# One queue or two for the experts' weights: moving the down weights' transfers from SyncE to ScalarE in a mixture-of-experts loop

## Chip, cores and metric

The kernel runs on one core of a Trainium2 chip. The metric is the device time of one execution in microseconds (us). A change is compared with the kernel before on the same chip.

## The reference, cut to what matters

One inference step of a decoder layer: attention and gating, cross-attention to a memory, then a mixture of experts over 256 prompt rows and 64 sample rows of width 2048. The change touches the mixture of experts alone:

```python
act = silu(einsum('nd,edf->nef', xf, w_gate)) * einsum('nd,edf->nef', xf, w_up)
act = act * comb[..., None]              # two experts of a group chosen for each row
y = einsum('nef,efd->nd', act, w_down)   # 16 experts, d = 2048, f = 512, float32
```

Each expert has a gate, an up and a down matrix of 4 MB each (2048 x 512 or 512 x 2048 in float32).

## The kernel before

The layer runs in stages, each a block in which every engine has its own program and the engines meet through semaphores. The stage of the change is the loop over **turns** near the end (lines 1777 to 1907). The router has sorted the chosen (row, expert) pairs into turns of 64 rows, each with one expert. `experts` holds the expert of each turn and `pairs` half the number of turns, both known only at run time; in this input there are 18 turns for 16 experts, so that two turns use the expert of the turn before.

In a turn:

- GpSimd (POOL) gathers the 64 rows of a turn from the scratch tensor `hn` into `rows_in` with an indirect DMA (L1817), a turn ahead.
- TensorE (PE) transposes them (L1844), VectorE (DVE) scales them into `hT_e` (L1893).
- TensorE multiplies by the gate and up weights `w_g` and `w_u` in four quarters (L1854, L1855; the two matmuls of a pair run side by side on the two halves of the output partitions). Then it transposes the next turn's rows (`turn_rows`, L1857), for which it waits for the gather.
- ScalarE (ACT) takes the silu (L1880), VectorE multiplies it in (L1900), TensorE transposes the result (L1862), and ScalarE copies it to `actT` (L1882).
- TensorE multiplies by the down weights `w_d` in four quarters (L1871).
- ScalarE copies one half of the result from PSUM to `y` (L1885), VectorE the other (L1906). When both are there, GpSimd scatters the two halves to the scratch tensor `moe_y` with two indirect DMAs (L1832). The rows' gather for the turn after next waits until both scatters have landed (L1825), and is issued after them on the same engine.

The weights have one buffer of 4 MB for each of the three matrices, loaded in quarters of 1 MB: four transfers into `w_g`, four into `w_u`, four into `w_d`. A quarter of the next turn's weights may be loaded when TensorE has used that quarter. `expert_loads` gives the transfers in the order gate and up quarter by quarter (entries 0 to 3, one semaphore for each pair), then down (entries 4 to 7). All of them are issued by SyncE (SP) on its own queue (L1805 to L1808), with the condition that the expert differs from the turn before; where it doesn't, the transfer moves nothing and the semaphore is counted up all the same. The first expert's twelve transfers are issued in the stage before, by the helper at L309.

The engine that issues a DMA fixes its queue: SyncE's transfers are on the profile's q1, ScalarE's on q10, GpSimd's on q0.

Of the kernel before, what the change touches and what calls it, by code (L numbers as in the profile page):

```python
# [53 lines left out]
NE = 16  # L54
# [8 lines left out]
TURNS_MAX = NE + 2 * (SEQ + NS) // NS  # L63
# [81 lines left out]
def trunk(nc, A, out, scratch, const_at):  # L145
    top = ExitStack()
    with top:
        def sb(scope, name, shape, dt=F32):
            return scope.enter_context(nc.sbuf_tensor(name, shape, dt))
# [3 lines left out]
        def sem(name, keep=False):  # L153
            handle = nc.alloc_semaphore(name=name)
            (kept_sems if keep else phase_sems).append(handle)
            return handle
# [11 lines left out]
        pool_passed = sem("pool_passed", True)  # L168

        n_const = sum(n for _, n in const_at.values())  # L170
        const = sb(top, "const", [P, n_const])

# [17 lines left out]
        with nc.Block() as block:  # L190
            @block.sync
            def _(sp):
                sp.dma_start(const[:, :], A["const"]).then_inc(const_loaded, 16)
                for dst, src in ((gain_attn, "g_attn_norm"), (gain_src, "g_mem_src"), (gain_mem, "g_mem_norm"),
                                 (gain_moe, "g_moe_norm")):
                    sp.dma_start(dst[:, :], A[src][0].rearrange("(p c) -> p c", c=KC)).then_inc(const_loaded, 16)
                sp.dma_start(gain_mix[0:64, :], A["g_nsa_out"][0].rearrange("(p c) -> p c", c=KC)).then_inc(const_loaded, 16)
                sp.dma_start(gain_mix[64:128, :], A["g_sgu_out"][0].rearrange("(p c) -> p c", c=KC)).then_inc(const_loaded, 16)
                sp.wait_ge(const_loaded, 16 * 7)
# [23 lines left out]
        def norm_transpose(tag, tiles, segs, stores=(), ahead=(), last=()):  # L223
# [8 lines left out]
            with ExitStack() as scope:  # L232
# [6 lines left out]
                @block.scalar  # L239
                def _(act):  # L240
                    for i, (src, _, _, loaded) in enumerate(tiles):
                        if loaded:
                            act.wait_ge(*loaded)
                        for j, (a, b) in enumerate(segs):
                            k = i * ns + j
                            if k:
                                act.wait_ge(squared, k)
                            act.activation(junk, src[:, a:b], ACT.Square,
                                           accum_out=ms[:, k:k + 1]).then_inc(squared, 1)
                    act.wait_ge(scaled, 1)  # L250
                    act.activation(ms[:, :], ms[:, :], ACT.Sqrt).then_inc(rooted, 1)
# [59 lines left out]
        def transpose_jobs(tag, jobs, loads=(), after=None):  # L311
# [6 lines left out]
            with nc.Block() as block:  # L318
# [5 lines left out]
                @block.tensor  # L324
                def _(pe):
                    if loads:
                        pe.wait_ge(loaded, 16 * len(loads))
                    if after:
                        pe.wait_ge(*after)
                    for n, (blocks, _) in enumerate(jobs):  # L330
                        b = n % 4
                        if n >= 4:
                            pe.wait_ge(copied[n % 2], n // 2 - 1)
                        for rows, cols, off, src in blocks:
                            mm = pe.transpose(bank[b][0:cols, off:off + rows], src, ident[0:rows, 0:rows])
                        mm.then_inc(turned[n % 2], 1)
# [1261 lines left out]
        pairs = sb(top, "pairs", [1, 1], I32)  # L1598
        experts = sb(top, "experts", [1, TURNS_MAX + 2], I32)
# [5 lines left out]
        gu_loaded, gu_used, d_loaded, d_used = ([sem(f"e_{n}{q}") for q in range(4)] for n in ("gu_loaded", "gu_used", "d_loaded", "d_used"))  # L1605

        def expert_loads(e):

            g = A["w_exp_gate"][0, bass.ds(e, 1)].rearrange("o (p c) f -> (o p) c f", c=KC)
            up = A["w_exp_up"][0, bass.ds(e, 1)].rearrange("o (p c) f -> (o p) c f", c=KC)  # L1610
            d = A["w_exp_down"][0, bass.ds(e, 1)].rearrange("o (p c) n -> (o p) c n", c=4)
            quarters = []
            for q in range(4):
                cs = slice(4 * q, 4 * q + 4)
                quarters.append((gu_used[q], [(w_g[:, cs, :], g[:, cs, :], gu_loaded[q]), (w_u[:, cs, :], up[:, cs, :], gu_loaded[q])]))
            return quarters + [(d_used[q], [(w_d[:, q, :], d[:, q, :], d_loaded[q])]) for q in range(4)]
# [160 lines left out]
        with ExitStack() as scope:  # L1777
# [8 lines left out]
                sem("e_" + n) for n in ("pe_passed", "slot_ready", "h_turned", "h_copied", "silu_ready", "act_ready", "a_turned", "a_copied",  # L1786
                                        "y_copied_a", "y_copied_d", "y_stored"))
            gathered = [sem(f"e_gathered{v}") for v in range(2)]
            UP = slice(NS, P)

            def turns(eng, body):
                n = eng.value_load(pairs[0:1, 0:1], min_val=NE // 2, max_val=TURNS_MAX // 2)
                with eng.Fori(0, n) as i:
                    for u in range(2):
                        body(i * 2 + u, u, i)

            with nc.Block() as block:
                @block.sync
                def _(sp):

                    n = sp.value_load(pairs[0:1, 0:1], min_val=NE // 2, max_val=TURNS_MAX // 2)
                    with sp.Fori(1, n * 2) as turn:
                        e = sp.value_load(experts[0:1, bass.ds(turn, 1)], min_val=0, max_val=NE - 1)
                        before = sp.value_load(experts[0:1, bass.ds(turn - 1, 1)], min_val=0, max_val=NE - 1)
                        for used, loads in expert_loads(e):  # L1805
                            sp.wait_ge(used, turn)
                            for dst, src, loaded in loads:
                                sp.dma_start(dst, src, cond=(e > before)).then_inc(loaded, 16)  # L1808
# [29 lines left out]
                def _(pe):  # L1838
# [10 lines left out]
                    def step(turn, u, i):  # L1849
                        pe.wait_ge(h_copied, turn * 2 + 2)  # L1850
                        for q in range(4):
                            pe.wait_ge(gu_loaded[q], turn * 32 + 32)
                            for c in range(4 * q, 4 * q + 4):
                                pe.matmul(bank[4 + u][0:NS, :], hT[:, u, c, :], w_g[:, c, :], start=(c == 0), stop=(c == KC - 1))  # L1854
                                mm = pe.matmul(bank[4 + u][UP, :], hT[:, u, c, :], w_u[:, c, :], start=(c == 0), stop=(c == KC - 1))  # L1855
                            mm.then_inc(gu_used[q], 1)
# [4 lines left out]
                        for k in range(4):  # L1861
                            mm = pe.transpose(bank[6][:, k * NS:k * NS + NS], act_w[UP, k:FF:4], ident[UP, UP])  # L1862
                        mm.then_inc(a_turned, 1)
# [10 lines left out]

                @block.scalar
                def _(act):
                    def step(turn, u, i):
                        act.wait_ge(gu_used[3], turn + 1)
                        act.wait_ge(act_ready, turn)
                        act.activation(gate[UP, :], bank[4 + u][0:NS, :], ACT.Silu).then_inc(silu_ready, 1)  # L1880
                        act.wait_ge(a_turned, turn + 1)
                        act.copy(actT[:, :, :], bank[6][:, 0:4 * NS].rearrange("p (k r) -> p k r", k=4)).then_inc(a_copied, 1)  # L1882
                        act.wait_ge(d_used[3], turn + 1)
                        act.wait_ge(y_stored, turn * 32)
                        act.copy(y[:, u, 0, :], bank[2 * u]).then_inc(y_copied_a, 1)  # L1885
                    turns(act, step)

                @block.vector
                def _(dve):
# [8 lines left out]
                    def step(turn, u, i):  # L1898
                        dve.wait_ge(silu_ready, turn + 1)
                        dve.scalar_tensor_tensor(out=act_w[UP, :], in0=bank[4 + u][UP, :],  # L1900
                                                 scalar=row_w[UP, bass.ds(turn, 1)], in1=gate[UP, :],
                                                 op0=ALU.mult, op1=ALU.mult).then_inc(act_ready, 1)
# [98 lines left out]
```

## Time and profile before

| | us |
|---|---|
| median of 3 runs | 2178.8 |
| lowest and highest | 2172.47 and 2181.87 |
| the profiled execution, its own time | 2173.51 |
| its span in the trace | 2171.4 |
| the loop over turns in the trace, first gate matmul to last copy of `y` | 1550.6 to 2124.5 |

The profile is of one execution. TensorE is busy 79% of the span, VectorE 19%, ScalarE 13%, GpSimd 3%. Times in the trace are counted from the span's start. PEclk is TensorE's granted clock as a share of full speed. A name with a q behind the engine (SPq, ACTq) is an instruction of its sequencer, such as the issue of a DMA. In a row of the timeline stand the start, the duration, the engine, the line, the operation, output<-input, the shape, the number of instructions that the row merges, and in brackets the idle time before it with what ended it.

### The profile page before, as it was taken

To read this page: it belongs to the slowest core of one execution; us is meant where nothing else is said; L and a number is where in the kernel's file an instruction comes from. 1 tells how busy PE (TensorE), PEld (TensorE's weight loads), DVE (VectorE), ACT (ScalarE), POOL (GpSimd) and SP (SyncE) were. 2 spreads that over 40 slices of the span, in tenths; PEclk is the share of its full clock that TensorE was granted. 3 is DMA by queue.
4 is the path that set the end of the run, shared out by engine and by line. 5 is a ranking of instruction groups with operands and counts; after the bars stand their busy time and mean duration, and the time that the engine had idled before them with its cause. 6 is when DMAs were issued, how large, how long until landed. Compare 5 with 4: busy or idle time off the path is not lost. (4 is left out here: it accounts for less than half of the span.)

```text
span 2171.4 us, 18914 instructions
## 1 busy us (share of the span) xinstructions
PE 1713.8 (79%) x7209; PEld 961.2 (44%) x7209; DVE 410.9 (19%) x828; ACT 283.2 (13%) x561; POOL 73.4 (3%) x96
## 2 busy tenths in 40 slices
PE   4699999937997588889769967786577878788781
PEld 2254444435555355677644435755323323233230
DVE  1110000031222343333340023112200000010104
ACT  1100000042221122222210011001000000000001
POOL 0000000000000000000000000000010010011010
PEclk9899999967997699855579979686687888798885
DMA  5354424043310445100052260027499699969984
GB/s 223 121 205 185 152 80 155 8 148 119 116 49 1 145 125 154 51 1 0 10 204 78 77 232 0 1 78 263 164 402 395 251 394 407 395 247 409 391 321 167
DMA packets 112001, 375.76 MB, mean 173 GB/s; under 512 B 18750, under 2 KB 46310, under 8 KB 82162
## 3 DMA queue, kind: packets, MB, share of 16 engines
q1 hardware_dynamic: 106258, 334.87, 40.8%
q0 software_dynamic: 5552, 31.99, 4.5%
q10 hardware_dynamic: 144, 8.26, 0.9%
q8 instruction: 31, 0.51, 0.1%
q14 instruction: 16, 0.13, 0.0%
HBM read 386.21 MB, written 26.49 MB: 190 GB/s over the span
## 5 line engine op out<-in xcount | busy, mean ns | idle before, releaser
L402 PE MATMUL bank<-w_in,hT 128*128 128x512 f32 (+1 forms) x640 | 259.1, 566 | 3.3 <-PEq L232 3.3
L1854 PE MATMUL bank<-w_g,hT_e 128*64 128x512 f32 x576 | 252.5, 597 | 0.9 <-DVE hT_e L1893 0.9
L1855 PE MATMUL bank<-w_u,hT_e 128*64 128x512 f32 x576 | 252.5, 597 | 0.0
L402 PEld LDWEIGHTS bank<-w_in,hT 128*128 128x128 f32 x640 | 117.2, 193 | 141.3 <-issue 141.3
L1871 PE MATMUL bank<-w_d,actT 128*64 128x512 f32 x576 | 166.1, 741 | 9.7 <-ACT actT L1882 9.7
L1854 PEld LDWEIGHTS bank<-w_g,hT_e 128*64 128x64 f32 x576 | 79.4, 138 | 167.3 <-issue 167.3
L747 PE MATMUL bank<-subT,w 128*128 128x504 f32 (+1 forms) x320 | 132.6, 545 | 0.0
L1844 PE MATMUL bank<-const,rows_in 64*128 64x64 f32 x304 | 38.0, 310 | 106.7 <-DMA rows_in<-scratch_hn,slot 106.7
L402 PE MATMUL bank<-w_out,mixT 128*128 128x512 f32 x256 | 112.4, 600 | 3.3 <-PEq L232 3.3
L1871 PEld LDWEIGHTS bank<-w_d,actT 128*64 128x64 f32 x576 | 48.8, 171 | 114.5 <-issue 114.5
L1844 PEld LDWEIGHTS bank<-const,rows_in 64*128 64x128 f32 x304 | 35.1, 201 | 122.1 <-issue 122.1
L1855 PEld LDWEIGHTS bank<-w_u,hT_e 128*64 128x64 f32 x576 | 79.4, 138 | 0.0
L402 PEld LDWEIGHTS bank<-w_out,mixT 128*128 128x128 f32 x256 | 49.0, 193 | 64.8 <-issue 64.8
L747 PEld LDWEIGHTS bank<-subT,w 128*128 128x128 f32 x320 | 55.4, 206 | 32.3 <-issue 31.6
L406 PE MATMUL bank<-w_in,hT 128*64 128x256 f32 (+1 forms) x640 | 67.8, 371 | 0.0
L446 DVE COPY Z<-bank 128x512 f32 (+2 forms) x10 | 6.4, 643 | 316.5 <-PE bank L402 316.5
L1900 DVE SCALAR_TENSOR_TENSOR act_w<-bank,row_w,gate 64x512 f32<-64x512 f32 x18 | 13.6, 757 | 249.8 <-ACT gate L1880 249.8
L402 PE MATMUL bank<-w_mem,hmT 128*128 128x512 f32 x128 | 55.2, 593 | 1.9 <-PEq L232 1.9
L406 PEld LDWEIGHTS bank<-w_in,hT 128*64 128x64 f32 x640 | 44.1, 146 | 26.4 <-issue 6.8
L736 PEld LDWEIGHTS bank<-const,rawg 128*128 128x128 f32 (+1 forms) x320 | 38.5, 146 | 35.6 <-issue 34.7
L1464 PE MATMUL bank<-hT_mem,w_q 128*128 128x384 f32 x128 | 44.4, 512 | 10.4 <-PEq L232 10.4
L1061 PE MATMUL bank<-v_in,pT 128*128 128x256 f32 x192 | 45.6, 387 | 7.3 <-ACT pT L1099 7.3
(353 smaller groups left out, 1856.5 us busy)
## 6 DMA issues: line engine op xcount, KB each, us to landing
w_g<-in_w_exp_gate SPq DMA_DIRECT2D x72, 1024.0 KB
w_u<-in_w_exp_up SPq DMA_DIRECT2D x72, 1024.0 KB
w_d<-in_w_exp_down SPq DMA_DIRECT2D x72, 1024.0 KB
w_in<-in_w_in SPq DMA_DIRECT2D x9, 4096.0 KB, 13.1
w_out<-in_w_out SPq DMA_DIRECT2D x4, 4096.0 KB
k_in<-in_cache_sel_k SPq DMA_DIRECT2D x64, 128.0 KB
v_in<-in_cache_sel_v SPq DMA_DIRECT2D x64, 128.0 KB, 2.3
w_mem<-in_w_mem_k SPq DMA_DIRECT2D x1, 4096.0 KB
```

The source lines that it names most:

```text
L402: mm = pe.matmul(bank[4 * u + r][:, 0:width], hT[:, c, r * P:(r + 1) * P], wbuf[u][:, c, 0:width], start=(c == 0), stop=(c == chunks - 1))
L406: mm = pe.matmul(bank[4 * u + r][64 * h:64 * h + 64, 0:width // 2], hT[:, c, r * P:r * P + NS], wbuf[u][:, c, h * (width // 2):(h + 1) * ( ...
L446: dve.tensor_copy(dst(r), bank[4 * u + r][:, 0:width]).then_inc(copied[u], 1)
L736: mm = pe.transpose(bank[q % 4][:, g * n:g * n + n], rawg[0:n, q // 4, a:a + P], ident[0:n, 0:n])
L747: mm = pe.matmul(bank[4 + u][:, 0:heads * nk], w1[:, u, 8 * r + q, :], x[:, :, r:r + nk], start=(q == 0 and r == 0), stop=(q == 7 and r == 1))
L1061: mm = pe.matmul(bank[3][:, 256:256 + KVW], p, v, start=(n == 0), stop=(n == len(terms) - 1))
L1464: mm = pe.matmul(bank[h][:, 0:TILES * P], w_q[:, c, h * MD:(h + 1) * MD], hT[:, c, :], start=(c == 0), stop=(c == KC - 1))
L1844: mm = pe.transpose(bank[6 + h][:, k * NS:k * NS + NS], rows_in[:, u, 8 * h + k:D:KC], ident[0:NS, 0:NS])
L1854: pe.matmul(bank[4 + u][0:NS, :], hT[:, u, c, :], w_g[:, c, :], start=(c == 0), stop=(c == KC - 1))
L1855: mm = pe.matmul(bank[4 + u][UP, :], hT[:, u, c, :], w_u[:, c, :], start=(c == 0), stop=(c == KC - 1))
L1871: mm = pe.matmul(bank[2 * u + n // 2][lane, :], actT[:, q, :], w_d[:, q, 512 * n:512 * n + 512], start=(q == 0), stop=(q == 3))
L1900: dve.scalar_tensor_tensor(out=act_w[UP, :], in0=bank[4 + u][UP, :], scalar=row_w[UP, bass.ds(turn, 1)], in1=gate[UP, :], op0=ALU.mult, op ...
```

## The change

The down weights' transfers leave SyncE's program. ScalarE issues them on its own queue, each after TensorE has used that quarter, between its copy of `actT` and its copy of `y`. For that ScalarE reads the turn's and the next turn's expert from `experts`. Its wait for the fourth down quarter, which stood there before, is now the last of four. One turn of transfers more than before is issued (for the turn after the last), and at the end of the loop ScalarE waits until all down transfers have been counted.

```diff
+            act_passed = sem("e_act_passed")
...
-                        for used, loads in expert_loads(e):
+                        for used, loads in expert_loads(e)[0:4]:
                             sp.wait_ge(used, turn)
                             for dst, src, loaded in loads:
                                 sp.dma_start(dst, src, cond=(e > before)).then_inc(loaded, 16)
...
                 def _(act):
+                    expert_of = lambda turn: act.value_load(experts[0:1, bass.ds(turn, 1)], min_val=0, max_val=NE - 1)
+                    act_total = act.value_load(pairs[0:1, 0:1], min_val=NE // 2, max_val=TURNS_MAX // 2) * 2
+
                     def step(turn, u, i):
...
                         act.copy(actT[:, :, :], bank[6][:, 0:4 * NS].rearrange("p (k r) -> p k r", k=4)).then_inc(a_copied, 1)
-                        act.wait_ge(d_used[3], turn + 1)
+                        e, previous = expert_of(turn + 1), expert_of(turn)
+                        for q, (used, loads) in enumerate(expert_loads(e)[4:8]):
+                            act.wait_ge(used, turn + 1)
+                            for dst, src, loaded in loads:
+                                act.dma_start(dst, src, cond=(e > previous)).then_inc(loaded, 16)
                         act.wait_ge(y_stored, turn * 32)
                         act.copy(y[:, u, 0, :], bank[2 * u]).then_inc(y_copied_a, 1)
                     turns(act, step)
+                    for q in range(4):
+                        act.wait_ge(d_loaded[q], act_total * 16 + 16)
+                        act.sem_inc(act_passed, 1)
```

How the instructions stand on ScalarE, in one turn of the loop (`gate` is the silu's output, `actT` the transposed activations, `y` the result that is scattered). Before:

```order
L1880 ACTIVATE gate<-bank_2 64x512
L1882 COPY actT<-bank_3 128x256
L1884 REGISTER_ALU
L1885 COPY y<-bank_0 128x512
L1878 REGISTER_ALU
```

And in the changed kernel, whose lines are numbered a few higher, from the second of two register reads that follow the copy of `actT` (TENSOR_LOAD reads a value into a register, ISA stands for register work, assertions and waits):

```order
L1878 TENSOR_LOAD experts
L1878 ISA x2
L1891 ISA
L1891 DMA w_d<-in_w_exp_down 128x2048
L1891 ISA
L1891 DMA w_d<-in_w_exp_down 128x2048
L1891 ISA
L1891 DMA w_d<-in_w_exp_down 128x2048
L1891 ISA
L1891 DMA w_d<-in_w_exp_down 128x2048
L1892 REGISTER_ALU
L1893 COPY y<-bank_0 128x512
```

Two register reads and four DMA issues now stand ahead of the copy of `y`, the fourth issue directly before it.

On SyncE the end of a turn's transfers, before:

```order
L1808 DMA w_g<-in_w_exp_gate 128x2048
L1808 DMA w_u<-in_w_exp_up 128x2048
L1808 DMA w_d<-in_w_exp_down 128x2048 x4
L1802 ISA
L1802 COMPARE_AND_BRANCH
```

And in the changed kernel:

```order
L1809 DMA w_g<-in_w_exp_gate 128x2048
L1809 DMA w_u<-in_w_exp_up 128x2048
L1803 ISA
L1803 COMPARE_AND_BRANCH
L1798 UNCONDITIONAL_BRANCH
```

SyncE goes from the last up quarter directly to the next turn; its eight gate and up transfers keep their order and their waits.

## Rows read from the trace of the kernel before

**Rows 1.** What TensorE waits for in the loop (page's part 5; waits, 1560 to 2130).

```profile
L1854 PE MATMUL bank<-w_g,hT_e 128*64 128x512 f32 x576 | 252.5, 597 | 0.9 <-DVE hT_e L1893 0.9
PE bank L1844 <- DMA rows_in<-scratch_hn,slot: 98.6, 17, 7.6
```

**Rows 2.** Windows: engines' busy us, PEclk, DMA share, GB/s; two stretches and a gather.

```profile
1711.00:1914.00 203.00, 161.60 (x730) 60.26 (x728) 17.00 (x24) 13.13 (x21) 19.27 (x25) 0.84 1.01 398
...
1627.00:1632.00 5.00, 0.00 (x0) 0.00 (x0) 0.00 (x0) 0.00 (x0) 0.00 (x0) 0.51 1.03 233
1603.00:1613.00 10.00, 10.00 (x40) 3.08 (x38) 0.69 (x1) 1.61 (x2) 0.07 (x1) 0.82 1.01 420
```

**Rows 3.** Timeline across one turn's end, from the last down issue to the next turn's.

```profile
1611.29 0.33 SPq L1808 DMA_DIRECT2D w_d<-in_w_exp_down  x1
1611.38 0.59 ACT L1885 COPY y<-bank 128x512 f32<-128x512 f32 x1 [9.69 <-PE bank L1871]
1611.39 0.69 DVE L1906 COPY y<-bank 128x512 f32<-128x512 f32 x1 [10.09 <-PE bank L1871]
...
1612.93 1.01 POOL L1832 DMA_INDIRECT scratch_moe_y<-y,slot  x1 [23.01 <-DVE y L1906]
...
1614.24 0.99 POOL L1832 DMA_INDIRECT scratch_moe_y<-y,slot  x1 [0.30 <-issue]
...
1621.77 0.18 POOL L1814 COPY slot<-rows_at 128x3 int32 x1 [6.54 <-DMA scratch_moe_y<-y,slot]
...
1622.78 0.94 POOL L1817 DMA_INDIRECT rows_in<-scratch_hn,slot  x1 [0.82 <-POOL slot L1814]
...
1632.60 2.00 PE L1844 MATMUL bank<-const,rows_in 64*128 64x64 f32 x16 [7.61 <-DMA rows_in<-scratch_hn,slot]
...
1635.34 0.37 ACT L1882 COPY actT<-bank 128x256 f32<-128x256 f32 x1 [9.72 <-PE bank L1862]
...
1639.56 6.14 SPq L1808 DMA_DIRECT2D w_d<-in_w_exp_down  x4
```

**Rows 4.** SyncE's issues: three turns' downs that load, one pair that doesn't.

```profile
1672.52 6.73 SPq L1808 DMA_DIRECT2D w_d<-in_w_exp_down  x4
1682.64 0.10 SPq L1808 DMA_DIRECT2D w_g<-in_w_exp_gate  x1
...
1897.90 6.68 SPq L1808 DMA_DIRECT2D w_d<-in_w_exp_down  x4
...
2088.96 6.72 SPq L1808 DMA_DIRECT2D w_d<-in_w_exp_down  x4
```

**Rows 5.** Windows of 1 us at which the DMA engines run dry (DMA share, GB/s last).

```profile
1690.00:1691.00 1.00, 1.00 (x8) 0.29 (x6) 0.00 (x0) 0.00 (x0) 0.58 (x1) 1.00 0.38 156
...
1916.00:1917.00 1.00, 1.00 (x8) 0.37 (x6) 0.00 (x0) 0.00 (x0) 0.79 (x1) 1.00 0.06 25
...
2105.00:2106.00 1.00, 1.00 (x8) 0.42 (x6) 0.00 (x0) 0.00 (x0) 0.18 (x1) 1.00 0.32 131
```

**Rows 6.** Scatter and gather with no weights queued: timeline of GpSimd and TensorE.

```profile
1690.42 0.94 POOL L1817 DMA_INDIRECT rows_in<-scratch_hn,slot  x1 [0.82 <-POOL slot L1814]
...
1710.58 0.99 POOL L1832 DMA_INDIRECT scratch_moe_y<-y,slot  x1 [0.30 <-issue]
1714.90 0.18 POOL L1814 COPY slot<-rows_at 128x3 int32 x1 [3.33 <-DMA scratch_moe_y<-y,slot]
...
1695.69 2.00 PE L1844 MATMUL bank<-const,rows_in 64*128 64x64 f32 x16 [3.08 <-DMA rows_in<-scratch_hn,slot]
```

**Rows 7.** DMA queues in 1617 to 1621 (a scatter): packets, MB, share of 16 engines.

```profile
q1 hardware_dynamic: 188, 1.39, 82.8%
q0 software_dynamic: 159, 0.31, 20.1%
```

**Rows 8.** A DMA issue on ScalarE, elsewhere in the kernel (timeline).

```profile
134.34 1.32 ACTq L502 DMA_DIRECT2D out_win_k_s<-in_cache_win_k  x1
```

**Rows 9.** SyncE's read of an expert's number (line 1803; ns min/median/max).

```profile
L1803 SPq TENSOR_LOAD <-experts x17: 263/269/282, 1541.9 to 2062.5; - x17
```

## The prediction

> **What bounds the kernel now.** I read in this order: which engine TensorE waits for in the loop, how full the DMA engines are, one turn's end as a timeline, and then the same steps in a turn without loads.
>
> TensorE never waits for weights. Ahead of its 576 gate matmuls it idles 0.9 us in all, and ahead of the transposes of gathered rows 98.6 us in 17 waits [rows 1]. So the loop goes round a chain that holds no weight transfer: copy of `y`, scatter, gather, transposes, silu product, down matmuls, copy of `y`. The timeline prices it [rows 3]. Both copies of `y` begin at 1611.4 and end at 1611.97 (ScalarE) and 1612.08 (VectorE). The scatters are issued at 1612.93 and 1614.24, and their landing lets the next step begin at 1621.77. The gather goes out at 1622.78 and its rows reach TensorE at 1632.60, after 7.6 us of idleness.
>
> The DMA engines are the second bound and sit close behind. From 1711 to 1914, six turns that load, their share is 1.01 at 398 GB/s [rows 2]. It is contention with weights that makes scatter and gather slow. With weights queued, the second scatter takes 7.5 us from issue to the step after it (1614.24 to 1621.77) and the gather 9.8 us (1622.78 to 1632.60) [rows 3]; with none queued, 4.3 us (1710.58 to 1714.90) and 5.3 us (1690.42 to 1695.69) [rows 6]. One full weight queue thus costs the scatter 3.2 us and the gather 4.5 us.
>
> How much is queued? A quarter of one matrix is 1.049 MB, and weights alone move at 420 GB/s [rows 2], so 2.5 us each and 10.0 us for four downs. Three stretches of loading turns end in the trace, each when the next turn needs no new expert (the issue at 1682.64 lasts 0.10 us instead of 0.33 and moves nothing [rows 4]) or at the loop's end. The last turn's first down is issued at 1672.52, 1897.90 and 2088.96 [rows 4], and the engines run dry at about 1690.4, 1916.1 and 2105.3 [rows 5]. Between lie 17.9, 18.2 and 16.3 us. Less 10.0 us for the downs and 0.8 us for the scatter (20.1% of 4 us [rows 7]), 7.1, 7.4 and 5.5 us of gate and up transfers were still ahead when the first down was issued. I call that the backlog: in one queue it delays the downs, which are needed only at the next down matmuls, some 30 us after their first issue, and nothing else.
>
> **SyncE's side: nothing.** It loses four issues per turn of some 0.33 us. They were on nobody's path: it issues each as its quarter is used, and the 15 sets of 12 MB and their release times stay as they are. No gain is booked.
>
> **ScalarE's reads: nothing.** After the copy of `actT` (ends 1635.71 [rows 3]) it reads two experts, 0.27 us each as SyncE does it [rows 9], with register work between, say 1.2 us in all. The first down quarter is released later: SyncE issues it at 1639.56 [rows 3], 3.9 us after that copy's end. The cover is TensorE's first quarter; without it each turn would pay the 1.2 us.
>
> **ScalarE's fourth issue: +0.4 us per loading turn.** It stands directly before the copy of `y`, and takes 0.33 us on SyncE [rows 3]. With a wait and register work I take 0.5 us; VectorE's copy ends 0.1 us later than ScalarE's today, which leaves 0.4 us before GpSimd may scatter. Behind it queue the scatter, the gather and TensorE. The bounds are 0.2 us (issue overlapped with the wait for the bank) and 1.3 us (the first issue on ScalarE's queue in this kernel took 1.32 us [rows 8]). I take the near end, since that row is a DRAM-to-DRAM copy of 4 MB and the SyncE row is this very transfer. Where the issue moves nothing it costs 0.1 us.
>
> **Third queue at the scatter: up to +2.5 us per loading turn.** Today q0, the scatter's, meets one full queue. In 1617 to 1621 q0 has 159 packets, q1 188 [rows 7]: they take turns. A scatter pair is 128 data packets, 8 on each engine. With downs on q10 each may have to let a second weight packet of 8 KB pass, 0.31 us at 420 GB/s over 16 engines: 8 x 0.31 = 2.5 us. The bounds are 0 (the engines don't divide time so) and 3.2 us (the measured cost of a first queue). Will both queues be full then? Four down issues take 6.14 us from the first's start to the fourth's end and the fourth lasts 0.33 us [rows 3], so the first stands 5.8 us ahead of the fourth, here at 1605.5. The scatters go out 7.4 and 8.7 us after it (1612.93 and 1614.24). With 7 us of backlog and 10 us of downs sharing equally, both still are. The gather goes out 17.3 us after the first down, when the downs are about through; I book nothing for it and up to 4.5 us as bound.
>
> The Trainium skill (DMA: Bandwidth & Descriptors, Queues, rings and completion order) says that each DMA engine goes round the queues that have work, a packet at a time. By that rule the full 2.5 us would fall due whenever both weight queues hold work, as in the count above; rows 7 agree for two queues, and no row shows three.
>
> **Why this can't add up to 15 x 2.9 us.** The DMA work is unchanged, and the engines are never idle in a loading stretch. A longer chain gives them time to work the backlog off, and without backlog the downs are gone before the scatter. The stretch can grow only by the backlog that is no longer there at its end. I let 2.5 us remain: at 1.5 us, backlog and downs (11.5 us) are done as the scatter's packets begin to move and contention is nil; near 4 us it is whole. Then the three stretches grow by (7.1 + 7.4 + 5.5) - 3 x 2.5 = 12.5 us. This takes in ScalarE's 0.4 us: the stretches hold 4, 6 and 5 turns that load, with 3, 5 and 4 turn ends between them, and at up to 2.9 us each these are enough to eat 3 to 5 us.
>
> **The three light turns: -2 us.** After each stretch comes a turn that loads nothing. There the chain alone counts: +0.4 us each from the down issued before it. Its scatter, though, meets 4 us less of queue; of the 3.2 us that a full queue costs I take a third, -1 us each. Together about -2 us.
>
> **Sum.** 12.5 - 2 = +10.5 us. The profiled execution took 2173.5 us (span 2171.4 and 2.1 us around it), 5.3 us under the median of 2178.8. So 2184 us against it, and 2189 us in a run like the median: +0.5%. That 0.5%, 11 us, is about what a measurement of this kernel can tell from no change.
>
> **Rivals.**
>
> *Nothing to see (about 2181).* The downs are through before the scatter's packets move, or the engines serve both weight queues as if they were one. For it: the downs get half the engines from the start instead of waiting for the backlog. Against it: equal sharing leaves downs at 7 to 9 us. Left is the chain's 0.4 us, of which the light turns show all and the loading turns part: +1 to +4 us. The Trainium skill (same page, Issuing engines are not separate DMA queues) holds that issuing from several engines saves sequencer time alone. By that rule the change would be worth 0, since SyncE's time is on no path; the full share in rows 2 agrees.
>
> *ScalarE pays much more (about 2203).* The fourth issue costs 1.3 us as in rows 8. Then the chain is 1.2 us longer in 15 turns, 18 us, and this is chain time, which a worked-off backlog doesn't give back. With about half of the backlog's 12.5 us, +24 us. If the gather meets three queues too, two or three turns add 4.5 us each, up to 2213. It decides from about 0.8 us per issue on. Against it: 0.33 us for the same transfer [rows 3].
>
> *Faster (about 2167).* Backlog falls so low that the engines run dry before the scatter, which then costs 4.3 us instead of 7.5. The place is the seven microseconds after the downs' first issue. For this the engines must get through more per turn, say because two weight queues keep them at 420 GB/s where a gather now brings them to 233 for 5 us [rows 2], worth up to 2.2 us per turn. It decides when the backlog at the first down falls to 0. At 3.2 us in four of the 15 turns it is -12 us. Against it: the share is 1.03 during the gather, so there is no idle time to fill.
>
> **Chances.** My forecast 0.44, half of it on either side of +0.5%; nothing to see 0.23; ScalarE dear or gather hit 0.23; faster 0.10. So faster by over 0.5% 0.10, within 0.5% 0.45, slower by over 0.5% 0.45. The two likeliest cases alone span 2176 to 2196. The range goes from 2172 (the faster case half true) to 2212 (1.3 us per issue, and the gather hit).
>
> **What would show it.** Right: the copy of `y` on ScalarE begins about 0.5 us after VectorE's instead of with it; the time from the first down issue to the engines running dry shrinks from 18 us to 13 or 14 at a stretch's end; in the first loading turns the second scatter takes 9 to 10 us instead of 7.5, later ones about 8; the gather stays at 9.8; q10 carries 63 more MB (15 x 4 x 1.049) and q1 as many fewer; still no wait for weights. Wrong: TensorE waiting for a gate or up quarter (they lose half the engines while downs are queued; today they are in at 1672.52 + 7.1 = 1679.6, about when the gate matmuls begin), an issue on ScalarE of 0.8 us or more, a gather above 11 us, or a scatter at 7.5 us with backlog unchanged, which would mean that a third queue costs nothing.

## Result and profile after

The change costs time. After it, the median is 2202.78 us of 4 runs (2197.12 to 2208.57), against 2180.34 us of the kernel before on the same chip (4 runs): ratio 1.0117, 95% interval 1.0087 to 1.0148. The medians are 22.4 us apart, the ratio makes it 25 us. A second comparison (below) gave 1.0125, 1.0104 to 1.0145. I had forecast 2189.0 us, range 2172 to 2212, with slower and within 0.5% equally likely: the range held, the size was short by half or more.

The profiled execution took 2200.7 us, span 2198.9, 27.5 us more than the span before. First its line for the gate matmuls and the waits of 1560 to 2150 (total us, times, longest), to be read against [rows 1].

```profile
L1855 PE MATMUL bank<-w_g,hT_e 128*64 128x512 f32 x576 | 252.3, 596 | 0.9 <-DVE hT_e L1904 0.9
```

```profile
PE bank L1845 <- DMA rows_in<-scratch_hn,slot: 127.4, 17, 10.6
```

TensorE still never waits for weights (0.9 us). Its waits for gathered rows grew from 98.6 to 127.4 us: all of the loss passes this one wait, and none of it is a late weight. Next the two queues over the whole span.

```profile
q1 hardware_dynamic: 97618, 271.95, 33.5%
q10 hardware_dynamic: 8784, 71.18, 8.3%
```

63 MB moved from q1 to q10, as the change says. Now the end of the turn that [rows 3] shows, in the timeline of the kernel after.

```profile
1610.59 3.78 ACTq L1891 DMA_DIRECT2D w_d<-in_w_exp_down  x3
1613.90 0.69 DVE L1917 COPY y<-bank 128x512 f32<-128x512 f32 x1 [9.99 <-PE bank L1872]
1614.48 0.58 ACT L1893 COPY y<-bank 128x512 f32<-128x512 f32 x1 [10.19 <-PE bank L1872]
1615.95 1.00 POOL L1833 DMA_INDIRECT scratch_moe_y<-y,slot  x1 [24.04 <-ACT y L1893]
1617.26 0.99 POOL L1833 DMA_INDIRECT scratch_moe_y<-y,slot  x1 [0.30 <-issue]
...
1626.34 0.18 POOL L1815 COPY slot<-rows_at 128x3 int32 x1 [8.09 <-DMA scratch_moe_y<-y,slot]
1627.34 0.94 POOL L1818 DMA_INDIRECT rows_in<-scratch_hn,slot  x1 [0.82 <-POOL slot L1815]
...
1637.16 2.00 PE L1845 MATMUL bank<-const,rows_in 64*128 64x64 f32 x16 [9.66 <-DMA rows_in<-scratch_hn,slot]
```

Read three distances. ScalarE's copy of `y` starts 0.58 us after VectorE's, where both started together. The first scatter is issued 2.05 us after VectorE's copy begins, where it was 1.54, and what released it is now ScalarE. From the second scatter's issue to the copy of `slot` it is 9.08 us, where it was 7.53. The gather is the same here, 9.82 us. Between, these are the queues (packets, MB, share) in 1614 to 1620, and in 1620 to 1624:

```profile
q10 hardware_dynamic: 348, 2.52, 101.0%
```

```profile
q1 hardware_dynamic: 102, 0.84, 49.7%
q10 hardware_dynamic: 84, 0.57, 33.8%
q0 software_dynamic: 131, 0.29, 18.4%
```

No gate or up transfer is left when the two scatters are issued, here and in every loaded turn but the first; q1 fills again with the next turn's quarters, which SyncE issues from 1617.53, and then the scatter meets both.

The loop from the first copy of `y` to the eighteenth grew by 27.5 us. Summed over its 17 turns in the two timelines, that is +8.1 us from VectorE's copy to the first scatter, +14.4 us from the second scatter to the copy of `slot`, +6.4 us from gather to TensorE, and -1.5 us in the rest. One place was in none of my terms: the turn after a light one. In the kernel before, the second scatter there is issued at 1710.58 and the next step comes at 1714.90 [rows 6]; SyncE's first gate issue stands between them:

```profile
1711.37 0.35 SPq L1808 DMA_DIRECT2D w_g<-in_w_exp_gate  x1
```

And the kernel after, in the same turn:

```profile
1715.37 0.99 POOL L1833 DMA_INDIRECT scratch_moe_y<-y,slot  x1 [0.30 <-issue]
1722.01 0.18 POOL L1815 COPY slot<-rows_at 128x3 int32 x1 [5.66 <-DMA scratch_moe_y<-y,slot]
...
1715.89 0.35 SPq L1809 DMA_DIRECT2D w_g<-in_w_exp_gate  x1
```

The gate issue, 0.79 us behind the scatter's before, is now only 0.52 us behind it, and the scatter takes 6.6 us instead of 4.3. The two turns of this kind hold 4.7 of the 14.4 us above, the 15 loaded ones 9.7. Last, windows: five loading turns, from copy of `y` to copy of `y`, one microsecond in the middle of that stretch, and the two between which the engines run dry at its end.

```profile
1744.10:1921.40 177.30, 128.51 (x582) 48.42 (x580) 14.15 (x20) 11.57 (x18) 15.53 (x20) 0.82 1.00 380
...
1850.00:1851.00 1.00, 1.00 (x6) 0.28 (x4) 0.69 (x1) 0.39 (x1) 0.00 (x0) 1.00 0.59 246
...
1929.00:1930.00 1.00, 1.00 (x7) 0.28 (x4) 0.00 (x0) 0.00 (x0) 0.00 (x0) 1.00 0.97 397
1930.00:1931.00 1.00, 1.00 (x8) 0.30 (x6) 0.00 (x0) 0.00 (x0) 0.00 (x0) 1.00 0.36 143
```

The share reads 1.00, and yet the rate is 380 GB/s; before, the same five turns (1737.5 to 1904.3) had 399 at a share of 1.01, as the longer window of [rows 2]. In the middle of the stretch there is a microsecond at 0.59: the backlog is already gone there.

### The profile page after: what moved, and what is told of

Same layout as the page of the kernel before. It is cut to its first block and busy times, and to the rows that moved or that the text cites. A ratio compares the mean times of both kernels' runs of the same rounds, so it can differ in the third digit from the quotient of the medians.

```text
span 2198.9 us, 19140 instructions
## 1 busy us (share of the span) xinstructions
PE 1710.6 (78%) x7209; PEld 960.1 (44%) x7209; DVE 411.1 (19%) x828; ACT 283.0 (13%) x562; POOL 73.2 (3%) x96
## 5 line engine op out<-in xcount | busy, mean ns | idle before, releaser
L747 PEld LDWEIGHTS bank<-subT,w 128*128 128x128 f32 x320 | 55.3, 205 | 32.3 <-issue 31.6
L1911 DVE SCALAR_TENSOR_TENSOR act_w<-bank,row_w,gate 64x512 f32<-64x512 f32 x18 | 13.6, 756 | 249.5 <-ACT gate L1884 249.5
```

Of the source, the lines that this page charges most:

```text
L747: mm = pe.matmul(bank[4 + u][:, 0:heads * nk], w1[:, u, 8 * r + q, :], x[:, :, r:r + nk], start=(q == 0 and r == 0), stop=(q == 7 and r == 1))
```

## Experiments

Two theories stood after this. **Late copy**: the fourth down issue ahead of ScalarE's copy of `y` costs the time. **Second queue**: two queues that both hold weights slow the scatter and the gather. Times are medians; the difference is between medians, to the kernel before on the same chip. The ratio is taken over all executions and is not quite that of the two medians.

| kernel | time, us | before, us | ratio, 95% interval | difference, us |
|---|---|---|---|---|
| after_again | 2202.67 | 2175.15 | 1.0125 (1.0104 to 1.0145) | +27.5 |
| y_first | 2185.19 | 2175.15 | 1.0053 (1.0037 to 1.0070) | +10.0 |
| delay_only | 2188.77 | 2175.15 | 1.0062 (1.0047 to 1.0078) | +13.6 |
| up_on_act | 2227.31 | 2175.15 | 1.0238 (1.0213 to 1.0263) | +52.2 |
| half | 2180.30 | 2175.02 | 1.0031 (1.0015 to 1.0047) | +5.3 |
| delay_double | 2203.07 | 2175.02 | 1.0125 (1.0104 to 1.0146) | +28.1 |
| ahead_before | 2155.79 | 2175.02 | 0.9916 (0.9898 to 0.9933) | -19.2 |
| ahead_after | 2187.39 | 2175.02 | 1.0064 (1.0039 to 1.0090) | +12.4 |
| hold_before | 2181.78 | 2175.05 | 1.0030 (1.0013 to 1.0047) | +6.7 |
| hold_delay | 2193.77 | 2175.05 | 1.0081 (1.0049 to 1.0113) | +18.7 |

**after_again** is the changed kernel unaltered.

> The changed kernel once more, so that the three kernels beside it can be held against it on one chip: 20 to 25 us above the kernel before by every theory.

+27.5 us, a little above what I had written, and the same as the first comparison within the intervals.

**y_first** puts the copy of `y` between the third and the fourth down issue.

```diff
                         for q, (used, loads) in enumerate(expert_loads(e)[4:8]):
                             act.wait_ge(used, turn + 1)
+                            if q == 3:
+                                act.wait_ge(y_stored, turn * 32)
+                                act.copy(y[:, u, 0, :], bank[2 * u]).then_inc(y_copied_a, 1)
                             for dst, src, loaded in loads:
                                 act.dma_start(dst, src, cond=(e > previous)).then_inc(loaded, 16)
-                        act.wait_ge(y_stored, turn * 32)
-                        act.copy(y[:, u, 0, :], bank[2 * u]).then_inc(y_copied_a, 1)
```

> The changed kernel with ScalarE's copy of y ahead of its fourth down issue, so that the copy starts with VectorE's again; both queues keep their loads. Theory one (the wait is ScalarE's issue: the copy of y 0.6 us late, and nothing else): the loss goes, 0 to +4 us on the kernel before. Theory two (the second full queue slows the scatter and the gather: 14 and 6 of the 27 us between the traces): only the 8 us between VectorE's copy and the first scatter come back, +12 to +18 us on the kernel before, the scatter still at 8 to 8.5 us from its second issue to the copy of the slot.

+10.0 us. Its timeline, in the same turn:

```profile
1602.52 3.85 ACTq L1894 DMA_DIRECT2D w_d<-in_w_exp_down  x3
1607.61 0.58 ACT L1892 COPY y<-bank 128x512 f32<-128x512 f32 x1 [9.22 <-PE bank L1872]
1607.84 0.34 ACTq L1894 DMA_DIRECT2D w_d<-in_w_exp_down  x1
...
1609.16 1.00 POOL L1833 DMA_INDIRECT scratch_moe_y<-y,slot  x1 [22.47 <-DVE y L1918]
1610.46 0.99 POOL L1833 DMA_INDIRECT scratch_moe_y<-y,slot  x1 [0.30 <-issue]
1619.37 0.18 POOL L1815 COPY slot<-rows_at 128x3 int32 x1 [7.92 <-DMA scratch_moe_y<-y,slot]
```

The copy starts with VectorE's (1607.62) and the scatter is released by VectorE, as before the change; the scatter still takes 8.91 us. Over the loop the step from second scatter to `slot` is 14.5 us longer than before, gather to TensorE 1.6 us, and all else 1.5 us shorter: 14.6 us in this one trace, where the medians are 10.0 apart. So a second queue alone costs some 10 us (8 to 15 by the interval), and it is the scatter that pays. The late copy alone cannot be the cause; the time fell between my two bands, below the second's 12.

**delay_only** is the kernel before with a dummy copy that makes ScalarE late.

```diff
                         act.wait_ge(d_used[3], turn + 1)
+                        act.copy(gate[0:NS, :], bank[2 * u][0:NS, :])
                         act.wait_ge(y_stored, turn * 32)
```

> The kernel before with one more copy of bank, 64 x 512 and as long as that of y (0.59 us), on ScalarE ahead of its copy of y in every turn: ScalarE is as late as in the changed kernel, and every weight is still issued by SyncE. Theory one (all of the loss is this lateness, a part of it through what the later scatter meets on the queue): +18 to +25 us. Theory two: 18 turns x 0.5 us, +6 to +11 us, the scatter at 7.0 to 7.6 us as before.

+13.6 us, between the two expectations: more than 18 x 0.3 us (the first scatter comes at 1.85 us instead of 1.54, so my 0.5 was too much as well). In the timeline the loop has +5.3 us of this lateness itself, +6.7 us at the gather, and +4.2 us at the scatter. The last is odd: in 15 turns the scatter is as before (108.2 us in all against 109.1), and in the two after a light one it goes from 4.3 and 4.4 to 6.8 and 6.9 us. The first of them:

```profile
1712.19 0.99 POOL L1832 DMA_INDIRECT scratch_moe_y<-y,slot  x1 [0.30 <-issue]
1718.97 0.18 POOL L1814 COPY slot<-rows_at 128x3 int32 x1 [5.79 <-DMA scratch_moe_y<-y,slot]
...
1712.67 0.35 SPq L1808 DMA_DIRECT2D w_g<-in_w_exp_gate  x1
```

SyncE's first gate issue comes 0.48 us behind the second scatter's and ends (1713.02) before the scatter's does (1713.18). In the kernel before it ended after it (1711.72 against 1711.57). The copy was 0.3 us late; what that changes here is which issue ends first, and hold_delay below tests whether this is the reason.

**up_on_act** leaves the copy of `y` alone and puts another matrix on the second queue.

```diff
-                        for used, loads in expert_loads(e):
+                        for q, (used, loads) in enumerate(expert_loads(e)):
                             sp.wait_ge(used, turn)
-                            for dst, src, loaded in loads:
+                            for dst, src, loaded in loads[0:1]:
...
+                        for q, (used, loads) in enumerate(expert_loads(e)[0:4]):
+                            act.wait_ge(used, turn + 1)
+                            if q == 3:
+                                act.wait_ge(act_ready, turn)
+                                act.activation(gate[UP, :], bank[4 + u][0:NS, :], ACT.Silu).then_inc(silu_ready, 1)
+                            for dst, src, loaded in loads[1:2]:
+                                act.dma_start(dst, src, cond=(e > previous)).then_inc(loaded, 16)
```

> A second queue without a late copy: SyncE issues gate and down, ScalarE each quarter of up as it is used (the fourth after its silu, where it then waits for TensorE anyway); the copy of y is as before. Theory one: no issue stands ahead of the copy of y, so 0 to +4 us. Theory two: gate and up fill two queues at once while the gather and the scatter run, so both are slowed: the gather by 0.5 to 2 us a turn, the scatter by 1, together +15 to +35 us.

+52.2 us, with no late copy in it: beyond the upper end of theory two. Its waits from 1560 to 2180:

```profile
PE bank L1845 <- DMA rows_in<-scratch_hn,slot: 155.8, 17, 13.3
```

The 15 loaded scatters take 135.4 us instead of 109.1 (9.0 us each against 7.3), and the gathers 30.0 us more over the loop (10.4 to 13.0 us each where weights are queued). Each byte is still moved once; what differs is that two queues hold weights during scatter and gather both.

**half** has only the first two down quarters on ScalarE.

```diff
-                        for used, loads in expert_loads(e)[0:4]:
+                        for used, loads in expert_loads(e)[0:4] + expert_loads(e)[6:8]:
...
-                        for q, (used, loads) in enumerate(expert_loads(e)[4:8]):
+                        for q, (used, loads) in enumerate(expert_loads(e)[4:6]):
...
+                        act.wait_ge(d_used[3], turn + 1)
                         act.wait_ge(y_stored, turn * 32)
```

> The changed kernel with only the first two quarters of down on ScalarE's queue and the last two on SyncE's; no issue stands ahead of the copy of y. Whole down on the second queue with an early copy of y stood 10.0 us above the kernel before (y_first). Theory A (the scatter is slowed by what the second queue still holds when it starts): the first two quarters are landed or nearly so by then, so most of the 10 us goes, 0 to +4. Theory B (the two queues cost whenever both hold loads, since the order of landing and the rate are worse): about half, +4 to +7.

+5.3 us, about half of y_first, in theory B's band. But the interval (+3.3 to +10.2) reaches into A's, and the timeline speaks for both: the scatter is 1.2 to 1.5 us longer in the first four turns and equal to before in four of the next five. I don't take a law from it.

**delay_double** has two dummy copies (the first scatter at 2.55 us).

```diff
+                        for lane in (slice(0, 32), slice(32, 64)):
+                            act.copy(gate[lane, :], bank[2 * u][lane, :])
```

> The kernel before with two more copies ahead of ScalarE's copy of y (the first scatter 0.9 us later than before instead of 0.3). Theory A (most of what a late copy costs is a step: in the turn after a light one the scatter then meets the first gate and up transfers, and 0.3 us is enough for that; the rest of the turns give the delay back or pay it once): +0.6 us a turn at most on top of delay_only's 13.6, so 14 to 24 us. Theory B (each 0.3 us of lateness costs 13.6): +38 to +42.

+28.1 us: neither. Theory A was too low, since I let loading turns give delay back; B's proportion is off too. The loop's timeline shows 17.2 us of lateness (17 x 1.01), passed on in full, +7.9 us in the scatters of the two turns after light ones (7.9 and 8.7 us) and +6.0 us at the gathers, less some 4 us elsewhere. The 15 loaded scatters are at 108.3 us, untouched. These are the windows of five loading turns, from copy of `y` to copy of `y`, in the kernel before, in delay_only and in delay_double:

```profile
1737.50:1904.30 166.80, 129.20 (x582) 48.46 (x580) 14.16 (x20) 11.59 (x18) 15.59 (x20) 0.83 1.01 399
```

```profile
1743.10:1914.60 171.50, 129.01 (x582) 48.75 (x580) 14.18 (x21) 13.97 (x24) 15.53 (x20) 0.82 1.01 390
```

```profile
1748.60:1925.60 177.00, 129.81 (x582) 48.80 (x580) 14.16 (x21) 17.35 (x29) 15.59 (x20) 0.81 1.00 379
```

**ahead_before** and **ahead_after** take the scatter out of the gather's way: the scatter's indices get a tile of their own.

```diff
-                        pool.wait_ge(y_stored, turn * 32)
                         pool.wait_ge(h_turned, turn * 2)
                         gather(turn + 1, 1 - u)
+                        pool.wait_ge(y_stored, turn * 32)
+                        pool.sem_inc(pool_passed, 1)
+                        pool.tensor_copy(slot_out[:, u, :], slot[:, u, 1:3]).then_inc(out_ready, 1)
+                        pool.wait_ge(out_ready, turn + 1)
                         pool.wait_ge(y_copied_a, turn + 1)
```

> The kernel before with the gather's indices in a tile of their own (the scatter's are copied to slot_out), so that the gather for the next turn is issued right behind the scatter of the last one and doesn't wait until that has landed. If the chain from the copy of y over scatter and gather to TensorE sets the loading turn (TensorE waits some 6 to 8 us a turn for rows_in), it falls to what the weights' transfers need, 31.6 to 32.5 us a turn against 33.5: 10 to 30 us faster. If the transfers alone set it, 0 to -5 us.

> The same edit on the changed kernel. If the second queue and the late copy cost only by way of the scatter and the gather behind it, they now cost nothing or the few us by which the copy is late: within 8 us of ahead_before. If two queues also lower the rate of the weights (380 against 399 GB/s in the windows), 15 us or more above ahead_before.

ahead_before is 19.2 us faster than the kernel before: the chain over scatter and gather did set the loading turn. ahead_after is 31.6 us slower than ahead_before, though no chain leads over the scatter any more, so "only by way of the scatter" falls. What TensorE waits for, first in ahead_before, then in ahead_after:

```profile
PE bank L1859 <- DMA w_u<-in_w_exp_up: 61.1, 23, 6.1
...
PE bank L1849 <- DMA rows_in<-scratch_hn,slot: 15.6, 7, 8.1
```

```profile
PE bank L1860 <- DMA w_u<-in_w_exp_up: 57.3, 8, 11.0
PE bank L1850 <- DMA rows_in<-scratch_hn,slot: 47.9, 12, 8.1
```

The waits for rows take in one of 8.1 us ahead of the first turn, in both kernels; inside the loop they are 7.5 and 39.7 us. With one queue the rows are almost always there and the weights are the bound. With two, the gather meets both queues: in the six turns in which TensorE of ahead_before waits for rows, they reach it 9.5 to 10.5 us after the issue; in ahead_after it is 13.5 to 14.5 us in four of the same turns and 10 us in the two after a light one. The waits for weights are about the same in total (61.1 and 57.3 us), but with two queues they are few and long. The same place in both, the last load before the first light turn, in TensorE's timeline:

```profile
1676.08 1.11 PE L1859 MATMUL bank<-w_g,hT_e 128*64 128x512 f32 x1 [4.02 <-DMA w_u<-in_w_exp_up]
...
1689.85 10.04 PE L1876 MATMUL bank<-w_d,actT 128*64 128x512 f32 x32 [0.54 <-ACT actT L1887]
```

```profile
1690.95 1.12 PE L1860 MATMUL bank<-w_g,hT_e 128*64 128x512 f32 x1 [9.00 <-DMA w_u<-in_w_exp_up]
...
1699.58 8.78 PE L1877 MATMUL bank<-w_d,actT 128*64 128x512 f32 x32 [0.54 <-ACT actT L1891]
```

The engines run dry at about the same time in both in this first stretch, as these windows of ahead_before and of ahead_after show.

```profile
1690.00:1691.00 1.00, 1.00 (x4) 0.38 (x6) 0.00 (x0) 0.00 (x0) 0.00 (x0) 0.50 0.63 262
```

```profile
1691.00:1692.00 1.00, 1.00 (x4) 0.39 (x6) 0.00 (x0) 0.00 (x0) 0.00 (x0) 0.50 0.49 205
```

In one queue the order of landing is the order of use: up is long there when the last transfer lands, and the down matmuls start at 1689.85. In two, the downs of the same turn share the engines with gate and up (1.05 MB on q10 and 1.10 MB on q1 in 1670 to 1675). The queues of ahead_after in 1689 to 1690 and in 1690 to 1691 (packets, MB, share):

```profile
q10 hardware_dynamic: 28, 0.22, 92.6%
q0 software_dynamic: 8, 0.02, 7.2%
q1 hardware_dynamic: 1, 0.00, 0.1%
```

```profile
q10 hardware_dynamic: 40, 0.29, 82.7%
```

So q1, and with it up, has its last packet before 1690, and only some 0.5 MB of the downs comes behind it. TensorE has stood 9 us for that up quarter while nearly all of a down set was coming in that it couldn't use yet; the down matmuls start 9.7 us later. The changed kernel hides this wait, since there gate and up land well before they are used.

This is one place, and how much of the 31.6 us the order of landing costs is not shown. Nor is the rate of the weights the reason that I had written beside the band of 15 us or more: from a stretch's first gate issue to the engines running dry it takes 137, 210 and 173 us in ahead_before and 140, 212 and 175 in ahead_after, some 7 us more of the 26.8 by which the loop is longer. The rest, some 19 us, passes from the engines running dry to the next stretch's first gate issue or, at the end, to the last copy of `y`: TensorE is further behind the transfers. The pair also differs in ScalarE's late copy of `y`, which puts each scatter, and the gather behind it, some 0.4 us later; its share was not taken apart.

**hold_before** and **hold_delay** let SyncE issue the next gate quarter only when the last scatter has landed, in the kernel before and in delay_only.

```diff
+                        sp.wait_ge(y_stored, (turn - 1) * 32)
                         for used, loads in expert_loads(e):
```

> The kernel before, but SyncE waits until the scatter of the last turn has landed before it issues the next turn's first gate quarter (in before that issue comes 0.8 us after the second scatter's). Theory A (a scatter is slowed by the weights that stand on the queue ahead of it and by those issued while it runs): in loading turns the scatter gets 0.5 to 2 us shorter than 7.3, in the turns after a light one it stays 4.3. The queue then runs dry for some us a turn, so the time may be anywhere from -10 to +60 us; it is the scatter that is looked at.

> The same hold in delay_only (ScalarE's copy of y late). Theory A (the step of 2.5 us in the two turns after a light one comes from gate and up transfers that get in ahead of the late scatter): with the hold these two scatters are back at 4.3 to 4.5 us, although the copy is as late as in delay_only, and the distance to hold_before is the direct part alone, 5 to 8 us. Theory B (the late copy costs 13.6 us in some other way): the distance stays at 12 us or more and the two scatters at 6.8.

The scatters in the two turns after light ones fall to 2.98 and 2.99 us in hold_before, lower than I had written, and to 2.99 and 2.98 us in hold_delay, where the copy is as late as in delay_only (6.8 and 6.9). From hold_delay:

```profile
1717.08 0.99 POOL L1833 DMA_INDIRECT scratch_moe_y<-y,slot  x1 [0.31 <-issue]
1720.07 0.18 POOL L1815 COPY slot<-rows_at 128x3 int32 x1 [2.00 <-DMA scratch_moe_y<-y,slot]
...
1720.14 0.35 SPq L1809 DMA_DIRECT2D w_g<-in_w_exp_gate  x1
```

So the step in those turns does come from gate and up transfers that get in ahead. The other half of theory A is refuted: in loading turns the scatter stays at 7.0 to 7.9 us though nothing is issued during it. It pays for what is queued when it starts. The distance between the two kernels is 12.0 us by medians, on the border of theory B's, and 6.7 us by the loops of the two traces; with intervals of 0.2 and 0.3% on the two that doesn't settle the total, only the scatter. In the traces the lateness itself is 5.3 us of the distance, all scatters together 0.6 and the gathers 0.1: with the hold, in which SyncE's issue moves along with the scatter, a late copy no longer costs anything at the gather.

## Why the prediction was right in kind and short in size

- **SyncE's side, nothing; ScalarE's reads, nothing.** Nothing in the new profile contradicts either: no wait for weights, and `d_used` still covers the reads.
- **ScalarE's fourth issue, +0.4 us a loading turn.** As a duration nearly right: +0.5 us at the first scatter, and 0.33 to 0.35 us for the issue. What such lateness costs was undersized. delay_only loses 13.6 us for 0.3 us a turn, delay_double 28.1 for 1.0. Taken in proportion between these two (an estimate), the next 0.2 us, which the real issue adds over delay_only, are worth (28.1 - 13.6) / 0.70 x 0.20 = 4 us. Where the issue moves nothing the first scatter is still 0.26 us later, not 0.1.
- **The sum from parts.** 10.0 (y_first) + 13.6 (delay_only) + 4 = 28 us, and after_again has 27.5. That they fit so well is in part luck: by the loops of the traces y_first and delay_only have 14.6 and 16.9 us, together more than the 27.5 of the kernel after, so the parts overlap. In the trace of the kernel after, what delay_only shows too (lateness 8.1, the two scatters after light turns 4.7, gathers 6.4) is 19 us, the 15 loaded scatters 9.7. By these medians and this trace the late copy weighs more than the second queue, some 17 to 19 us against 10, which the trace of y_first (14.6 for the second queue alone) leaves less sure; I had it the other way round.
- **Third queue at the scatter, up to +2.5 us a turn, nothing at the gather.** The direction held: 9.6, 9.1 and 8.1 us in the first turns, as forecast, and 118.8 us for the 15 loaded scatters against 109.1 before. The mean is 0.6 us (1.0 in y_first), well under the full count. It falls off along the loop: 3.9 us in the four scatters of the first stretch, 5.4 in six of the second, 0.5 in five of the third, where I had written about 8 us each and they are 6.5 to 7.5. In up_on_act, which has gate and up on two queues, it is 1.8 us. One reading under it was wrong: the scatter of 4.3 us [rows 6] was not one with no weights queued, since the next gate issue came 0.79 us behind it; with that held back it took 2.98 us (hold_before), so that a full queue costs some 4.3 us (7.3 on average against 2.98) and not 3.2. Nor were both weight queues full when the scatters were issued, as I had counted. q1 was empty by then (the queues in 1614 to 1620, above), and the third queue came with the next turn's gate and up quarters. The Trainium skill (DMA: Bandwidth & Descriptors, Queues, rings and completion order) lets each engine take queues in turn, which for three full ones gave my 2.5 us; the trace agrees in direction and in order of size.
- **The cap ("The stretch can grow only by the backlog that is no longer there at its end") failed.** This was the step that made the sum small. The backlog was given up as I wrote: from the last turn's first down issue to dry, 13.7 us (1677.93 to 1691.6), 14.1 (1916.27 to 1930.4) and 13.0 (2117.37 to 2130.4), forecast 13 to 14. But from copy of `y` to copy of `y` the stretches grew by 4.6, 12.5 and 8.8 us, 26.0 together, where the cap allowed 4.6, 4.9 and 3.0, or 12.5. The backlog that was to absorb the longer chain was no longer there: q1 is empty at the scatter already in the second turn. Stretches two and three begin with the turns after a light one, in which no backlog stands that could absorb anything (31.9 + 34.3 us instead of 29.8 + 31.9, and 33.7 + 34.3 instead of 30.0 + 33.3), and later in stretch two the backlog was used up and the windows show dips.
- **The premise behind it was a misreading of the share.** I took 1.01 for "no idle time to fill". Five loading turns of the same bytes took 166.8 us at 399 GB/s and a share of 1.01 before, 171.5 at 390 and 1.01 in delay_only, 177.0 at 379 and 1.00 in delay_double, where no queue was added at all. The share stayed while the rate followed the chain.
- **Light turns, -2 us.** +0.6, +1.3 and -0.5 us, +1.5 together, and no experiment looked at them. That a light turn leads to the sharpest step, in the scatter behind it, I did not see; it was visible in the trace of the kernel before as 0.79 us between two issues (1710.58 and 1711.37).
- **Rivals.** *Nothing to see* rested in part on the rule that issuing from another engine saves sequencer time alone (the Trainium skill, the same page, Issuing engines are not separate DMA queues); y_first and up_on_act contradict it for this kernel: a second queue cost 10 and 52 us. *ScalarE pays much more* had the total (2203), not the cause: the issue takes 0.35 us, not 1.3, and the passing on in full was right. *Faster* had no trace of itself.
- **Open.** The gathers took 6 to 7 us more in every kernel with a late copy, and only 1.6 in y_first. That they meet more gate and up transfers when they are issued later is likely: with SyncE's issue held back to the scatter's landing, the gathers take the same in total with a late copy as without (0.1 us apart), and some 13 us more than in the kernel before in both, since the gate and up transfers then start just ahead of them. No run was made for this question alone.

## What to carry over

Keep small transfers that a chain waits for apart from bulk ones, and the bulk in one queue in the order of use: a second queue of the same bytes gave no bandwidth, slowed the scatters, slowed the gathers too where it was full when they ran (up_on_act, ahead_after), and let most of a later need come in before an earlier one. A DMA issue is work of its engine, so put it behind the copy that others wait for. And never take a DMA share near 1 for a proof that transfers are the bound: look whether the rate is the highest seen (420 GB/s here), and whether anyone waits for the transfers; the decoupled gather (ahead_before) won 19 us from a loop that read 1.01.

## What the hardware showed unexpectedly

- A scatter's time has steps. With nothing on the engines 2.98 us; with the next gate issue ending just behind its own 4.3 to 4.9 (before, y_first, half, up_on_act); with it ahead 6.6 to 8.7 (after, after_again, delay_only, delay_double); with a backlog in one queue 7.2 to 7.3 on average (108 to 110 us in 15 turns, single ones 4.7 to 8.2), in five kernels alike, however late it starts and whatever is issued behind it.
- At a share of 1.00 to 1.01, the rate of five loading turns was anything from 379 to 399 GB/s. Only up_on_act at 357 GB/s showed a lower share, 0.96.
